# A PEER expert layer: V rows gathered per token with slots on partitions, U and V gathers in phases, loops unrolled

## The diff under test

V is gathered per token: one indirect DMA takes the 128 slots of one token, slots on partitions. For that the indices of a tile are transposed once (`idxT`), and so are its weights; these are spread into `Z`, in which each token has a window of 32 columns with its weights in one and zeros in the others. TensorE multiplies each token's window with its V rows, 512 columns twice, into one of four strips of 32 PSUM partitions, and consecutive tokens take consecutive strips. VectorE's sum over V, `vacc` and the diagonals are gone. A tile's 128 weights are made at once. The order of work is one list, made by `peer_schedule`, which every engine walks; in each period stand all U gathers of the next tile, and then, from `tail`, all V gathers of this one; four U gathers of the tile after it follow. V has 6 buffers, U 4 as before. No hardware loops are left in this part.

```diff
-RV = 8
-RD = 8
+RV = 6
+V_LAG = 4
+def peer_schedule():
...
+    for i in range(-1, CHUNKS):
+        n = i + 2
+        extra = {}
+        if n <= CHUNKS:
+            extra = {2: [("out", n, 0)], 4: [("out", n, 1)], 8: [("norm2", n, 0)], 10: [("hT", n, 0)],
+                     126: [("softmax", n, 0)]}
+            for hd in range(PH):
+                for step, item in enumerate(("q", "qT", "sc", "best", "sums", "pick")):
+                    extra.setdefault(14 + 14 * hd + 2 * step, []).append((item, n, hd))
...
+        tail = []
+        for o in range(SLOTS):
+            order += extra.get(o, [])
+            if i >= 0 and i + 1 < CHUNKS:
+                tail.append(("v", i, o))
+            elif i >= 0:
+                order.append(("v", i, o))
+            k = o + V_LAG if i >= 0 else o + V_LAG + early
+            if i + 1 < CHUNKS and k < SLOTS:
+                order.append(("u", i + 1, k))
+        order += tail
+        lead = [("u", i + 2, k) for k in range(V_LAG)] if i + 2 < CHUNKS else [None] * V_LAG
+        if i + 1 < CHUNKS:
+            order += [("gelu", i + 1, 0), lead[0], ("weigh", i + 1, 0), lead[1], ("wT", i + 1, 0)]
+        if i >= 0:
+            order += [("squares", i, 0)]
+        order += [lead[2]]
+        if i >= 0:
+            order += [("final", i, 0)]
+        if i + 1 < CHUNKS:
+            order += [("fill", i + 1, 0), ("start", i + 1, 0), lead[3]]
...
+        Z = sb("Z", [P, SLOTS * SUB + SUB])
...
+        def token(o):
+            return SUB * (o % NSUB) + o // NSUB
...
+                elif what == "v":
+                    turn, t = v_turn[n, k], token(k)
+                    if k == 0:
+                        pool.wait_ge(idxT_copied, n + 1)
+                        pool.wait_ge(sub_done, 1)
+                    after(pool, v_used, turn - RV + 1)
+                    gather(vb[:, turn % RV, :], "peer_v", idxT[:, n % 2, t:t + 1], v_loaded[turn % RV])
...
+                elif what == "v":
+                    turn, s, j = v_turn[n, k], k // NSUB, k % NSUB
+                    if k == 0:
+                        pe.wait_ge(fill_done, n + 1)
+                    pe.wait_ge(v_loaded[turn % RV], 16 * (turn // RV) + 16)
+                    lo = k * SUB + SUB - 1 - s
+                    for half in range(2):
+                        last = nc.tensor.matmul(acc[half][j * SUB:(j + 1) * SUB, :], Z[:, lo:lo + SUB],
+                                                vb[:, turn % RV, half * 512:(half + 1) * 512],
+                                                start=False, stop=(s == SUB - 1), tile_position=(0, j * SUB))
+                    last.then_inc(v_used, 1)
...
-            def add_v(dh, q, k):
-                dve.wait_ge(v_loaded[k % RV], 16 * (dh * (TOPK // RV) + k // RV) + 16)
-
-                dve.wait_ge(v_dve_used, freed(dh * (TOPK // 2) + k // 2))
-                nc.vector.scalar_tensor_tensor(out=vacc[:], in0=vb[:, k % RV, :], scalar=w[:, q, k:k + 1], in1=vacc[:],
-                                               op0=ALU.mult, op1=ALU.add).then_inc(v_dve_used, 1)
```

More of the change, by code:

```diff
@@ L1330, with after @@
 RU = 4
-RV = 8
-RD = 8
-PAIRS = PH // 2
-def freed(count):
-    return count + 10
+RV = 6
+V_LAG = 4
+def after(eng, sem, count):
+    if count > 0:
+        eng.wait_ge(sem, count)
+def peer_schedule():
+    order = [("out", 0, 0), ("out", 0, 1), ("keysT", 0, 0), ("norm2", 0, 0), ("hT", 0, 0)]
+    for hd in range(PH):
+        order += [("q", 0, hd)]
+        if hd:
+            order += [("sc", 0, hd - 1), ("best", 0, hd - 1), ("sums", 0, hd - 1), ("pick", 0, hd - 1)]
+        order += [("qT", 0, hd)]
+        if hd:
+            order += [("u", 0, 3 * hd - 3), ("u", 0, 3 * hd - 2), ("u", 0, 3 * hd - 1)]
+    order += [("sc", 0, PH - 1), ("best", 0, PH - 1), ("sums", 0, PH - 1), ("pick", 0, PH - 1), ("softmax", 0, 0)]
+    early = 3 * (PH - 1)
+    order += [("u", 0, k) for k in range(early, early + V_LAG)]
+    for i in range(-1, CHUNKS):
[4 more added lines that the diff above has]
+                     126: [("softmax", n, 0)]}
+            for hd in range(PH):
+                for step, item in enumerate(("q", "qT", "sc", "best", "sums", "pick")):
+                    extra.setdefault(14 + 14 * hd + 2 * step, []).append((item, n, hd))
+        if i + 1 < CHUNKS:
+            extra.setdefault(12, []).append(("idxT", i + 1, 0))
+        else:
+            for h in range(PH):
+                extra[40 + 4 * h] = [("us", CHUNKS, h)]
+                extra[84 + 4 * h] = [("vs", CHUNKS, h)]
+            extra[36] = [("start", CHUNKS, 0)]
+            extra[58] = [("gelu_s", CHUNKS, 0), ("weigh_s", CHUNKS, 0)]
+            extra[74] = [("gelu_s", CHUNKS, 1), ("weigh_s", CHUNKS, 1)]
+            extra[114] = [("squares", CHUNKS, 0), ("final", CHUNKS, 0)]
+        tail = []
[17 more added lines that the diff above has]
+            order += [("final", i, 0)]
+        if i + 1 < CHUNKS:
+            order += [("fill", i + 1, 0), ("start", i + 1, 0), lead[3]]
+    return [item for item in order if item is not None]
@@ L1420, in peer @@
         wq_loaded = sem("wq_loaded")
-        x_loaded = sem("x_loaded")
+        x_loaded = [sem(f"x_loaded{b}") for b in range(2)]
         mT_loaded = sem("mT_loaded")
         consts_done = sem("consts_done")
+        zeros_done = sem("zeros_done")
         sub_done = sem("sub_done")
@@ L1461, in peer @@
         sample_order = sem("sample_order")
-        pool_mark = sem("pool_mark")
-        dve_mark = sem("dve_mark")
-        sp_mark = sem("sp_mark")
         ident = res["ident"]
-        block = ctx.enter_context(nc.Block())
[L1470 to L1476, removed]
+        order = peer_schedule()
@@ new lines, in peer, with rows_of @@
+        u_turn = {(n, k): at for at, (what, n, k) in
+                  enumerate([item for item in order if item[0] in ("u", "us")])}
+        v_turn = {(n, k): at for at, (what, n, k) in
+                  enumerate([item for item in order if item[0] in ("v", "vs")])}
+        f_turn = {n: at for at, (what, n, k) in enumerate([item for item in order if item[0] == "final"])}
+        def rows_of(n):
+            return P if n < CHUNKS else NS
+        def token(o):
+            return SUB * (o % NSUB) + o // NSUB
@@ L1478, in _, with load_tile @@
+        block = ctx.enter_context(nc.Block())
         @block.sync
         def _(sp):
-            def load_tile(n, b, rows):
-                if rows == P:
-                    sp.dma_start(x2[:, b, :], io["x_prompt"][bass.ds(n * P, P)]).then_inc(x_loaded, 16)
+            def load_tile(n):
+                b = n % 2
+                after(sp, residual_done, n - 1)
+                after(sp, out_done, n)
+                if n < CHUNKS:
+                    sp.dma_start(x2[:, b, :], io["x_prompt"][n * P:(n + 1) * P]).then_inc(x_loaded[b], 16)
@@ new lines, in store_y, with spread_sample @@
+            def store_y(n):
+                sp.wait_ge(y_done, f_turn[n] + 1)
+                if n < CHUNKS:
+                    sp.dma_start(io["y_prompt"][n * P:(n + 1) * P], yt[:]).then_inc(y_stored, 16)
+                else:
+                    sp.dma_start(io["y_sample"], yt[0:NS, :]).then_inc(y_stored, 16)
+            def spread_sample():
+                b = CHUNKS % 2
+                places = [slice(k * NS, (k + 1) * NS) for k in range(TOPK)]
+                sp.wait_ge(h2_done, CHUNKS + 1)
+                sp.wait_ge(out_done, CHUNKS)
+                for to in places:
+                    sp.dma_start(mT[to].rearrange("p k t -> p (k t)"), h2[0:NS, b, :]).then_inc(rows_loaded, 16)
+                sp.wait_ge(idx_done, CHUNKS * PH + PH)
+                for k, to in enumerate(places):
+                    sp.dma_start(idx_r[to, :], idx[0:NS, b, :, k]).then_inc(places_loaded, 16)
+                sp.wait_ge(g_done, CHUNKS + 1)
+                for k, to in enumerate(places):
+                    sp.dma_start(g_r[to, :], g[0:NS, b].rearrange("p (h k) -> p h k", h=PH)[:, :, k])\
+                        .then_inc(rows_loaded, 16)
@@ L1495, in _ @@
                     .then_inc(wq_loaded, 16)
[L1497 to L1522, removed]
+            load_tile(1)
+            for i in range(CHUNKS):
+                if i + 2 <= CHUNKS:
+                    load_tile(i + 2)
                 else:
                     spread_sample()
[L1525 to L1533, removed]
+                    store_y(CHUNKS)
+                store_y(i)
+            sp.wait_ge(y_stored, 16 * (CHUNKS + 1))
         @block.gpsimd
@@ L1556, in stage @@
[L1556 to L1584, removed]
@@ L1587, in _ @@
[L1587 to L1608, removed]
-                gather(ub[:, h % RU, :], "peer_u", idx_r[:, h:h + 1], u_loaded[h % RU])
-                pool.wait_ge(v_pe_used if h % 2 else v_dve_used, freed(CHUNKS * SLOTS // 2 + h // 2 - RV // 2 + 1))
-                pool.sem_inc(pool_mark, 1)
-                gather(vb[:, h, :], "peer_v", idx_r[:, h:h + 1], v_loaded[h])
```

(240 more changed lines are left out.)

339 lines of the change are left out of this document (130 added, 209 removed).

## The computation

```python
def one(xb):                                   # xb: tokens x 1024
    q = (xb @ wq).reshape(TOKEN_BLOCK, PEER_HEADS, 2, PEER_DQ // 2)
    s = jnp.einsum('thcd,ckd->thck', q, subkeys)
    sv, si = lax.top_k(s, PEER_TOPK)           # 8 heads, top 16
    ...
    eidx = jnp.take_along_axis(cidx, top_pos, axis=-1)
    g = jax.nn.softmax(top_v.astype(jnp.float32), axis=-1).astype(xb.dtype)
    u = u_tab[eidx]
    a = jax.nn.gelu(jnp.einsum('td,thkd->thk', xb, u), approximate=False)
    v = v_tab[eidx]
    return jnp.einsum('thk,thkd->td', g * a, v)
```

## Baseline

| what | value |
|---|---|
| median time of 3 runs | 5126.7 us |
| the profiled execution's span | 5132.6 us |
| VectorE, TensorE, GpSimd, ScalarE busy | 3565.5, 3598.6, 2475.1, 600.5 us |
| moved by the queue of the gathers | 1124.21 MB, 60.6% of the DMA engines' time |
| gathers of U and of V | 1024 each of 128 rows, median 6.0 and 6.1 us from issue to landing |
| first index copy for a gather | 1788.05 us after the start |
| first burst of 12 gathers | issued 1.25 us apart, from 1789.63 us |

### One profiled run, no edit

How to read it: one execution, slowest core, us unless ns; L and a number is a source line. 1 busy time by engine, 2 the same in 40 slices (tenths; PEclk the granted TensorE clock), 3 DMA queues, 4 the chain that set the end, 5 groups by cost and what they waited for, 6 DMA issues and landing times.

```text
span 5132.6 us, 45374 instructions
## 1 busy us (share of the span) xinstructions
PE 3598.6 (70%) x9651; PEld 1762.3 (34%) x9651; DVE 3565.5 (69%) x8177; ACT 600.5 (12%) x1607; POOL 2475.1 (48%) x2248
## 2 busy tenths in 40 slices
PE   5799899899899646665666666665666656655665
PEld 3355355355355423232322323232232223222221
DVE  4357557556556487777787777778777777778775
ACT  2112122122122100010000000000001001000000
POOL 0000000000000047777777777777777777777774
PEclk7799999999899867777777777777777777777777
DMA  4210310310310359999999999999999999999996
GB/s 142 53 42 21 117 41 20 117 41 22 115 42 20 140 192 325 336 334 337 333 329 336 336 343 344 343 347 335 350 333 343 334 341 323 345 339 327 354 327 231
DMA packets 387545, 1212.76 MB, mean 236 GB/s; under 512 B 60792, under 2 KB 101296, under 8 KB 386392
## 3 DMA queue, kind: packets, MB, share of 16 engines
q0 software_dynamic: 308112, 1124.21, 60.6%
q1 hardware_dynamic: 79304, 87.29, 5.5%
HBM read 1181.66 MB, written 29.14 MB: 236 GB/s over the span
## 4 chain that ended last, share of the span: by engine, by line
issue 29%; POOL 14%; DMA 9%; DVE 7%; PE 5%; POOLq 1%; SPq 0%; DVEq 0%; ACT 0%; ACTq 0%
POOL c_ub L1541 7%; POOL weights L1541 6%; DMA weights<-in_peer_v,c_idx_v 6%; PE c_acc L1674 4%; DMA c_ub<-in_peer_u,c_idx_u 3%; DVE c_ub L1954 1%; POOL c_idx_v L1557 1%; DVE c_vacc L1970 1%; DVE c_si L1893 0%; PE c_psc L1665 0%; DVE c_rest L1894 0%; DVE c_si L1902 0%; PE c_pq L1645 0%; POOL c_idx_u L1557 0%; DVE c_sv L1899 0%
## 5 line engine op out<-in xcount | busy, mean ns | idle before, releaser
L1674 PE MATMUL c_acc<-weights,c_diag 128*128 128x512 f32 x2048 | 1487.9, 869 | 1162.5 <-DMA weights<-in_peer_v,c_idx_v 1134.9
L1954 DVE CUSTOM_DVE_ANT_0 c_ub<-c_ub,c_h 128x1024 f32<-128x1024 f32 x1024 | 1245.5, 1227 | 547.9 <-DMA c_ub<-in_peer_u,c_idx_u 512.0
L1541 POOL DMA_INDIRECT c_ub<-in_peer_u,c_idx_u x1024 | 1135.2, 1109 | 513.1 <-issue 276.1
L1541 POOL DMA_INDIRECT weights<-in_peer_v,c_idx_v x1024 | 1199.5, 1171 | 319.5 <-issue 311.2
L1674 PEld LDWEIGHTS c_acc<-weights,c_diag 128*128 128x128 f32 x2048 | 482.7, 258 | 1979.1 <-issue 1755.9
L821 PE MATMUL b_pj<-weights,b_hcB 128*128 128x512 f32 (+1 forms) x2560 | 1023.5, 557 | 1.1 <-ACT b_s_v L1049 1.1
L1970 DVE SCALAR_TENSOR_TENSOR c_vacc<-weights,c_w,c_vacc 128x1024 f32<-128x1024 f32 x512 | 656.2, 1282 | 20.0 <-DVE c_w L1962 15.1
L821 PEld LDWEIGHTS b_pj<-weights,b_hcB 128*128 128x128 f32 x2560 | 487.9, 192 | 487.7 <-issue 473.1
L482 POOL DMA_DIRECT2D weights<-in_w_in x40 | 36.0, 908 | 1118.3 <-PE b_pj L821 1096.2
L1645 PE MATMUL c_pq<-c_wq,weights 128*128 (+3 forms) x1152 | 281.7, 401 | 37.2 <-ACT weights L1768 36.5
L1645 PEld LDWEIGHTS c_pq<-c_wq,weights 128*128 128x128 f32 (+1 forms) x1152 | 218.5, 191 | 118.5 <-issue 52.5
(11 more groups left out here) (335 smaller groups left out, 3383.0 us busy)
## 6 DMA issues: line engine op xcount, KB each, us to landing
weights<-in_w_in POOLq DMA_DIRECT2D x32, 1024.0 KB, 8.0
b_hcB<-hT_d SPq DMA_DIRECT2D x32, 512.0 KB, 3.6
c_ub<-in_peer_u,c_idx_u POOLq DMA_INDIRECT x1024, 6.0
weights<-in_peer_v,c_idx_v POOLq DMA_INDIRECT x1024, 6.1
b_s_C<-in_state_mlstm_c SPq DMA_DIRECT2D x8, 1024.0 KB, 12.5
out_s_c<-b_s_C SPq DMA_DIRECT2D x8, 1024.0 KB
c_wq<-in_peer_wq SPq DMA_DIRECT2D x4, 2048.0 KB, 19.1
a_x<-in_x_prompt SPq DMA_DIRECT2D x8, 512.0 KB, 4.7
```

Of the source, the lines that this page charges most:

```text
L1541: nc.gpsimd.indirect_dma_start(out=out, out_offset=None, in_=io[table], in_offset=bass.IndirectOffsetOnAxis(ap=at, axis=0)).then_inc(loade ...
L1674: last = nc.tensor.matmul(acc[half][:], diag[:, (k // 2) % RD, :], vb[:, k % RV, half * 512:(half + 1) * 512], start=False, stop=False)
L1954: nc.vector.tensor_tensor_reduce(ub[:, k % RU, :], ub[:, k % RU, :], h2[:, b, :], 1.0, 0.0, ALU.mult, ALU.add, a[:, q, k:k + 1]).then_inc( ...
```

## On the chip

New time over old: 1.0944, so slower.

The changed kernel takes 5610.8 us (median of 4 runs, 5605.46 to 5622.02) against 5131.3 us for the kernel before, timed beside it (also 4 runs): ratio 1.0944, 95% interval 1.0914 to 1.0974. It is slower.

A forecast was written before the change was run, and what follows sets the result against it. It took U and V phases one after the other as the bound, U by buffer round and VectorE, V by TensorE: 1,780 + 110 + 230 + 7 x 492 + 212 + 25 = 5,800 us, range 5,560 to 6,170.

The forecast's parts named there:

- the pace before, 1.56 us a gather: Kernel before, late stretch: U and V gathers share DMA engines busy 0.94 at 343 GB/s, one 512 KB gather every 1.56 us.
- The U phase, predicted at 272 us and a turn of 8: U gathers of a tile: buffer round and VectorE's work partly add to 272 us; turning from V to U costs about 8.
- VectorE's work (225 us forecast: VectorE in a U phase: 128 dots are 167 us; finding the keys and the norm add some 58 us.
- the round of four buffers (237 us): U phase: landing, dot and wait take some 7.4 us for four gathers, 1.85 us each at worst, 237 us a tile.
- the rest of VectorE's work (58 us): U phase: finding the keys and the norm add some 58 us to the dots, an estimate.
- The V phase, predicted at 212 us: V matmuls of a tile: four at 0.386 us are 1.54 us, with load gaps 1.65 us, or 212 us a tile.
- 492: Tile period of the changed kernel: 492 us, counted seven times in the sum.
- the forecast of 5,800 us: Whole changed kernel: 5,800 us, range 5,560 to 6,170, with chance 0.94 of being slower.
- The clock: TensorE in the V phase: continuous matmuls should draw the high clock; if it stayed low, well over 6,500 us.
- a case of 5,060 us: Strongest other way, whole kernel: burst-pace gathers and overlapping matmuls, a tile 226 + 160 + 8 us; no chance of its own given.
- matmuls on neighbouring column strips to overlap: Condition of the 5,060 us case, on TensorE: matmuls on neighbouring column strips overlap.
- the pace of the burst, 1.25 us: Condition of the 5,060 us case: gathers run at the burst pace of 1.25 us.

## Afterwards

### Why the kernel got slower, and where the prediction was right and where not

**Main cause.** The order of the gathers made it slower. With all U gathers of the next tile first and then all V gathers of this one, VectorE's work (dots and key search, 220 us a tile) and TensorE's work on V (the 179 us V phase) no longer run at the same time, and a tile takes 466.8 us instead of 401.6. With the V gathers alone put back between the U gathers, and everything else of the change kept, a tile took 367.0 us and the kernel 4911.8 us: 699 us less than the changed kernel's 5610.8, and 4.2% less than the kernel before. What the rest of the change brings (V per token on TensorE, nothing of V on VectorE, unrolled code) is thus a gain, which the order more than spent. Some 47 of the 100 us a tile between the two orders are the round of four U buffers (below); the rest stays with eight, where VectorE's 212 us and the V phase still stand one behind the other.

**How a phase order loses.** All gathers go through GpSimd's queue and the DMA engines. In the kernel before and in the kernel with V put back, both are nearly full. The DMA engines were busy 0.94 and 0.97. GpSimd spent 737 of 810 us on issues and the pause of 0.3 us behind each before, and 747 of 800 us with V put back. It hardly waited for a buffer: before, 0.9 us for a V buffer and 26.2 us for a U buffer in the 810,

```profile
L1541 POOL DMA_INDIRECT c_ub<-in_peer_u,c_idx_u x259 | 286.7, 1107 | 114.2 <-issue 69.3 <-DVE c_a L1954 26.2 <-POOL c_idx_v L1557 14.8
```

and with V put back 54.7 us in the 800. In the phases of the changed kernel it does wait, as one engine alone has to give the buffers back: 107.1 of 292.6 us in a U phase (for VectorE), 51.9 of 179.7 us in a V phase (for TensorE).

```profile
L1592 POOL DMA_INDIRECT c_ub<-in_peer_u,c_idx x128 | 160.3, 1252 | 132.3 <-DVE c_a L1906 107.1 <-issue 25.2
L1592 POOL DMA_INDIRECT weights<-in_peer_v,c_idxT x128 | 120.8, 943 | 59.0 <-PE c_acc L1714 51.9 <-issue 7.0
```

The DMA engines were then busy 0.71 to 0.73 in the U phases (237 to 242 GB/s) and 0.98 to 0.99 in the V phases (371 to 374 GB/s), but a phase at the limit doesn't pay back a phase below it. The prediction put the pace before, 1.56 us a gather, down to the DMA engines; by these rows GpSimd's issuing explains it as well, and no run separates the two.

**The U phase, predicted at 272 us and a turn of 8, took 286 to 293 us.** The reasoning was right: VectorE's work (225 us forecast, 220 measured), and four buffers going round. The phase came out 6 to 13 us above the forecast with its turn, 280 us: the round of four buffers (237 us) and the rest of VectorE's work (58 us) added up almost in full, where the prediction let them overlap in part. With eight U buffers in place of four (and half of the query weights left out to make room) the phase fell to 241 us and the kernel took 5271.4 us, still slower than before. Another part, some 10 us a phase, was probably VectorE standing before the norm of the tile after next, whose projection waited for its input; the prediction had not seen it. With that norm, and the key searches with it, moved later in the period the kernel took 5557.1 us, 54 us less.

**The V phase, predicted at 212 us, took 178 to 181 us.** This is the term that was mis-sized. The four matmuls of a token had been priced one after the other, at 0.386 us each, as wide matmuls of the first part run, with 1.65 us a token after load gaps. The phase ran at 1.40 us, and TensorE did not set this: in two V phases a matmul started 0.04 us after the rows of a token had landed for 254 of 255 tokens, so TensorE stood ready. The DMA engines were busy 0.98 to 0.99; but GpSimd also waited 51.9 us a phase for one of the six V buffers, and their round alone (6.0 us from issue to landing, 1.90 us for the matmuls of a token) would give 1.32 us a gather, an estimate from these two figures. The number of V buffers was not varied, so which of the two set the 1.40 us is open. Seven periods that are (492 - 466.8) = 25 us shorter than forecast are 176 us of the 189 us by which the forecast of 5,800 us was too high; the U phase's opposite miss hid a part of this one. The clock was taken rightly: it was granted at 0.97 in the V phases, nearly all at the high level, where TensorE was busy for 170 of 180 us, and at 0.64 on average in the U phases, where it was busy for 81 of 290.

**The strongest way to a faster kernel had one condition right.** The prediction had named a case of 5,060 us, with a tile of 226 + 160 + 8 us. It asked for matmuls on neighbouring column strips to overlap, and they do. Where V rows of six tokens had landed while TensorE was kept from them, it went through them like this (start us, us; the changed kernel):

```profile
5395.97 3.75 PE L1704 MATMUL c_acc<-c_x,ident 128*128 128x512 f32 x4 [5.44 <-DVE c_yt L1883]
5399.66 4.04 PE L1714 MATMUL c_acc<-weights,c_Z 128*32 128x512 f32 x24
```

That is 4.04/6 = 0.67 us a token. A token that comes by itself takes 1.90 us for its four instructions, and two that come together hardly more (the kernel with V put back between U):

```profile
3017.71 1.90 PE L1712 MATMUL c_acc<-weights,c_Z 128*32 128x512 f32 x4 [1.74 <-DMA weights<-in_peer_v,c_idxT]
...
3023.20 1.92 PE L1712 MATMUL c_acc<-weights,c_Z 128*32 128x512 f32 x8
```

The Trainium skill, "TensorEngine Tiling (Array Packing)", section "Tiling Modes", says that different tiles of the array can load weights and multiply in parallel; these rows agree, with 0.67 us a token in a run of six against 1.90 us for one alone. The other condition, that the gathers run at the pace of the burst, 1.25 us, did not hold: the V phase came at 1.40 us and the U phase at 2.29, so the time did not end on that side.

**What stays open.** How the 225 us by which the kernel with V put back beats the kernel before divide between the lighter VectorE, the unrolled code and the single weighing per tile was not tried. GpSimd's rows give a reading, not a proof: an issue took it 1.139 us on average before (589.9 us for 518) and 1.068 us with V put back (597.2 us for 559), some 18 us a tile, and the index copies for each head, with the waits around them some 42 us in 810 or 21 us a tile, are gone; longer waits for buffers take about 9 us of this back. The tile is 34.6 us shorter.

### What to carry to other kernels

When two streams of loads share the DMA engines and feed two different engines, alternate them. Here a period then took 367 us, near the 358 us that 256 gathers need at the pace of the V phase, while in phases each stream's slowest link was paid one after the other (288 + 179 us). Before moving work from one engine to another, ask whether the order still lets both work at the same time; busy shares that fell on every engine while the span grew were the sign here that it didn't. A round of few buffers can set a pace of its own once the other stream is gone: with 5.3 us to landing, eight buffers in place of four were worth 47 us a phase.

### What the runs showed of the hardware that was not expected

An indirect gather takes GpSimd longer while a dot of VectorE runs: the same 128 rows of 4 KB were issued in 0.946 us on average for V, mostly with VectorE standing, and in 1.250 us for U, with single ones at 1.98. Here one such issue starts beside the second of two dots (the changed kernel, start us, us, of VectorE and of GpSimd):

```profile
3099.04 1.22 DVE L1906 CUSTOM_DVE_ANT_0 c_ub<-c_ub,c_h 128x1024 f32<-128x1024 f32 x1
...
3100.18 1.22 DVE L1906 CUSTOM_DVE_ANT_0 c_ub<-c_ub,c_h 128x1024 f32<-128x1024 f32 x1
```

```profile
3100.23 1.98 POOL L1592 DMA_INDIRECT c_ub<-in_peer_u,c_idx  x1 [0.30 <-issue]
3102.52 0.94 POOL L1592 DMA_INDIRECT c_ub<-in_peer_u,c_idx  x1 [0.30 <-issue]
```

The issue of 1.98 us starts just behind the start of the second dot and ends 0.81 us after that dot; the next one, which starts while VectorE stands, takes 0.94 us. This holds over the whole trace of the changed kernel: of its 2064 issues 529 start with more than 0.08 us of a dot still to run, and 509 of these end 0.76 to 0.87 us after that dot, so the issue waits for the dot; of the other 1535, 1519 take 0.92 to 0.96 us. The dots pay nothing: those that start beside a running issue take 1.225 us (median), the others 1.220. The Trainium skill, "SBUF — State Buffer", section "SBUF: two separate sides", says that an instruction of VectorE with two SBUF inputs and one of GpSimd that reads SBUF lock each other out of a shared port, whichever starts second waiting for the whole of the other. The dots have two such inputs, and the issues take their row numbers from SBUF; the waiting issues agree with it, the dots that start beside an issue and are not delayed don't. That the port is the cause was not tried: no run took the dots away from under the gathers.

The DMA engines moved 371 to 374 GB/s in the V phases against 343 in a late stretch of the kernel before, and the kernel with V put back kept 370 GB/s over 800 us. TensorE kept a granted clock of 0.97 in that kernel with matmul work in short pieces, 614 of 800 us, where the kernel before had 251.8 of 410 us and a granted clock of 0.75.
